# Norm and first projections interleaved by token tile in the opening feed-forward stage of a two-layer encoder

**Profiler page.** One profiled execution on the slowest core, in us unless ns is written; L12 is line 12 of the kernel. 1 busy time (PEld: TensorE's weight loads), 2 busy tenths in 40 slices (PEclk: granted clock), 3 DMA queues, 4 the chain that ended last, 5 costly groups with the idle time before them and its releaser, 6 DMA issues.

```text
span 2879.6 us, 31123 instructions; the slowest of 8 cores (2866.5 to 2879.6 us)
## 1 busy us (share of the span) xinstructions
PE 2631.3 (91%) x12224; PEld 1101.3 (38%) x12224; DVE 1282.5 (45%) x2019; ACT 796.7 (28%) x1147; POOL 329.9 (11%) x340
## 2 busy tenths in 40 slices
PE   5999999788888889999998999999677769999999
PEld 1444444333333234444443444444233323444443
DVE  3234434655555451443345234434678734324444
ACT  4110111355565441001114110012377712110100
POOL 0000000011111000000000000000055610000000
PEclk9999999899999989999998999999889979999999
DMA  5412122010001032212212221121011023121213
GB/s 144 77 31 37 30 45 33 8 30 16 16 19 23 15 52 37 37 27 40 45 23 44 37 37 30 30 44 23 4 21 26 2 52 52 30 42 32 37 30 117
DMA packets 56099, 105.88 MB, mean 37 GB/s; under 512 B 4624, under 2 KB 5776, under 8 KB 55952
## 3 DMA queue, kind: packets, MB, share of 16 engines
q0 software_dynamic: 44288, 83.90, 17.7%
q1 hardware_dynamic: 11664, 19.99, 2.3%
HBM read 179.37 MB, written 8.39 MB: 65 GB/s over the span
## 4 chain that ended last, share of the span: by engine, by line
PE 83%; ACT 8%; DVE 5%; issue 1%; DMA 1%; POOL 1%; SPq 0%; ACTq 0%; DVEq 0%; POOLq 0%
PE ps L288 83%; ACT arena L297 6%; DVE arena L300 3%; ACT L297 1%; DVE arena L304 1%; DMA arena<-xT 1%; POOL arena L304 0%; DVE arena L573 0%; DMA arena<-lru_wout 0%; ACT ps L297 0%; DVE arena L718 0%; SPq L326 0%; DVE arena L308 0%; POOL arena L782 0%; DVE arena L311 0%
## 5 line engine op out<-in xcount | busy, mean ns | idle before, releaser
L288 PE MATMUL ps<-arena 128*128 128x512 bf16 (+6 forms) x12224 | 2631.3, 380 | 244.8 <-ACT arena L297 139.4
L288 PEld LDWEIGHTS ps<-arena 128*128 128x128 bf16 (+2 forms) x12224 | 1101.3, 101 | 1774.3 <-issue 275.0
L297 ACT ACTIVATE arena<-ps 128x512 bf16<-128x512 f32 (+5 forms) x680 | 444.9, 661 | 1774.9 <-PE ps L288 1733.7
L304 DVE TENSOR_TENSOR arena<-arena,ps 128x512 bf16<-128x512 bf16 x352 | 242.0, 687 | 956.1 <-PE ps L288 956.1
L300 DVE SCALAR_TENSOR_TENSOR arena<-ps,arena 128x512 f32<-128x512 f32 (+3 forms) x688 | 503.2, 732 | 220.9 <-PE ps L288 219.1
L297 ACT ACTIVATE arena<-arena 128x512 bf16<-128x512 f32 (+4 forms) x338 | 250.1, 756 | 230.0 <-PE ps L288 127.3
L304 POOL TENSOR_TENSOR arena<-arena 128x512 bf16<-128x512 f32 (+2 forms) x112 | 180.6, 1616 | 475.6 <-PE ps L288 266.8
L300 DVE SCALAR_TENSOR_TENSOR arena<-arena,ps 128x512 bf16<-128x512 f32 (+1 forms) x224 | 167.5, 810 | 76.1 <-ACT ps L297 51.5
L439 POOL DMA_DIRECT2D arena<-ffn_win x88 | 62.5, 712 | 1209.0 <-PE ps L288 1208.1
L304 DVE TENSOR_TENSOR arena<-arena 128x512 bf16<-128x512 bf16 (+3 forms) x188 | 87.3, 476 | 94.5 <-ACT arena L297 92.6
L445 POOL DMA_DIRECT2D arena<-ffn_wout x88 | 47.3, 550 | 509.2 <-PE ps L288 508.5
(11 more groups left out here) (20 smaller groups left out, 78.9 us busy)
## 6 DMA issues: line engine op xcount, KB each, us to landing
arena<-ffn_win POOLq DMA_DIRECT2D x88, 512.0 KB, 5.3
arena<-ffn_wout POOLq DMA_DIRECT2D x88, 256.0 KB, 6.5
arena<-xT SPq DMA_DIRECT2D x32, 256.0 KB, 9.5
outT<-arena SPq DMA_DIRECT2D x32, 256.0 KB, 2.9
arena<-attn_win POOLq DMA_DIRECT2D x8, 768.0 KB, 8.5
arena<-lru_win POOLq DMA_DIRECT2D x8, 512.0 KB, 5.4
arena<-bias_tab SPq DMA_DIRECT2D x8, 256.0 KB, 2.9
arena<-attn_wout POOLq DMA_DIRECT2D x8, 256.0 KB, 4.5
```

The source lines that it names most:

```text
L288: self.P.op("pe", lambda e: e.matmul(out_ap, lhsT, rhs, start=start, stop=stop), reads=reads, writes=[self.ps_t[bank]])
L297: self.P.op("act", lambda e: e.activation(out=out, in_=in_, func=func, **kw), reads=reads, writes=writes)
L304: self.P.op(eng, lambda e: e.tensor_tensor(out=out, in0=in0, in1=in1, op=op), reads=reads, writes=writes)
```

**Timings so far.**

- time, median of 3 runs: 3065.8 us (2877.21, 3065.8, 3173.42)
- profiled execution: time, span: 2881.14 us, 2879.6 us
- TensorE busy: 2631.3 us (91%), 12224 matmuls
- VectorE busy: 1282.5 us (45%)
- ScalarE busy: 796.7 us (28%)
- chain that ended last: TensorE 83%, ScalarE 8%, VectorE 5%, DMA 1%
- TensorE in the first fortieth of the span (72 us): 5 tenths busy
- the same, second and third fortieth: 9 tenths or more

**Computes.**

```python
def rms_norm(x, gain):
    xf = x.astype(jnp.float32)
    y = xf * lax.rsqrt(jnp.mean(xf * xf, axis=-1, keepdims=True) + NORM_EPS)
    return (y * gain.astype(jnp.float32)).astype(x.dtype)

def swiglu_ffn(h, w_in, w_out):
    gate, up = jnp.split(h @ w_in, 2, axis=-1)
    return (jax.nn.silu(gate) * up) @ w_out
...
for layer in range(DEPTH):                 # DEPTH 2, D_MODEL 1024, D_FF 2816, SEQ 2048
    x = x + 0.5 * swiglu_ffn(rms_norm(x, norm_ffn_pre[layer]),
                             ffn_pre_w_in[layer], ffn_pre_w_out[layer])
    h = rms_norm(x, norm_mix[layer])
    # attention (layer 0) or recurrent block (layer 1), then a second feed-forward
```

**Patch.** In the first feed-forward alone, the norm of one token tile is followed by projections: block 0 on tile 0; then blocks 0 and 1 as far as normed tiles allow; then blocks 0, 1 and 2. Each chunk of tile 0 gets its own semaphore. The load of the second weight block waits for the last chunk of tile 0, that of the third for the last chunk of tile 1. The output weights of the first two groups of blocks are loaded after all this, instead of after blocks 0 and 1.

```diff
@@ init
-                                 self.sem_x[t], writes=[self.x_t[c][t]]))
-            for op in grp:
-                op.dma_val = grp[-1].dma_val
+                                 self.sem_x0[c] if t == 0 else self.sem_x[t], writes=[self.x_t[c][t]]))
+            self.x_last.append(grp[-1])
+            if t > 0:
+                for op in grp:
+                    op.dma_val = grp[-1].dma_val
@@ ffn
-        def load_win(j):
+        def load_win(j, extra=()):
...
-                  self.WA_sem[s], writes=[self.WA_t[s]])
+                  self.WA_sem[s], writes=[self.WA_t[s]], extra=extra)
...
+        first_phase = (fi == 0)
         for j in range(3):
-            load_win(j)
-        first_phase = (fi == 0)
+            load_win(j, extra=[self.x_last[j - 1]] if first_phase and j > 0 else ())
         if not first_phase:
             load_wout(0)
             load_wout(1)
-        self.rmsnorm(n)
+            self.rmsnorm(n)
...
-        def UG(gi, jl, j):
+        def UG(gi, jl, j, tiles=range(NT)):
...
-            for t in range(NT):
+            for t in tiles:
...
-            if j + 3 < NF:
+            if j + 3 < NF and NT - 1 in tiles:
                 load_win(j + 3)
-            if first_phase and j < 2:
-                load_wout(j)
...
+        if first_phase:
+            for t in range(NT):
+                self.rmsnorm_tile(n, t)
+                for j in range(min(t + 1, 3)):
+                    UG(0, j, j, range(t, t + 1) if t > j or j == 0 else range(0, t + 1))
+            load_wout(0)
+            load_wout(1)
         for gi, grp in enumerate(groups):
             for jl, j in enumerate(grp):
-                UG(gi, jl, j)
+                if not (first_phase and j < 3):
+                    UG(gi, jl, j)
```

More of the change, by code:

```diff
@@ L253, in __init__ @@
         self.sem_x = [self.P.new_dma_sem() for _ in range(NCH)]
+        self.sem_x0 = [self.P.new_dma_sem() for _ in range(NCH)]
+        self.x_last = []
         self.sem_o = self.P.new_dma_sem()
```

**After the run.** New time over old: 1.005, so close to no change.

| | before | after |
|---|---|---|
| time, median of 7 runs each | 2881.78 us | 2895.08 us |
| ratio of times | | 1.005, 95% interval 1.0036 to 1.0064 |
| profiled execution: time, span | 2881.14, 2879.6 us | 2892.78, 2891.2 us |
| TensorE busy | 2631.3 us | 2642.2 us |
| ScalarE table loads | 41 | 47 |

The kernel became slower by half a per cent, about 13 us. Executions in which half of the chip ran at a lower granted clock (up to 10% longer here with either kernel, up to 15% in the experiments) are left out of every ratio, though not of the medians.

The account below looks back on a forecast made before the run. TensorE was taken to bound the kernel behind the opening; the third block's end, summed from projections and exposed norm work less overlaps, came 8 us later. Counted from the lowest time, 2877.21 us, that gave 2885 us, range 2867 to 3070.

Parts of the forecast that it names:

- figure for the opening: Opening, up to the third weight block being projected: ends at 102 to 104 us instead of 96, 8 us later.
- The first tile: Start of the opening: holding two weight blocks back lands it about 6 us earlier, at some 19 us; norm ends about 27.5.
- The exposed work of each later tile: Opening, tiles 1 to 3: squares, logarithm and exponential, scaling and table loads expose 13 to 14 us, 1.7 us projecting hidden.
- The terms of the sum: Opening: 12 projections, 41 us; start at 22 us; 7 us exposed for tile 0, about 12 for each other tile.
- overlaps: Opening: an unsized deduction from the summed terms, giving the third block's end at 102 to 104 us.
- The table loads: Opening, tiles 1 to 3: counted, without a size of their own, within the 13 to 14 us exposed per tile.
- The premise: Behind the opening: TensorE runs without a break from 51.15 us, 91% busy over the span, so only the opening counts.
- The other side: Opening: first tile lands at 13 us and already loaded weights fill the short gaps, giving 2872 us; no separate chance given.

**Why the prediction was wrong, though its figure for the opening was right.**

The forecast was 2885 us: 8 us of loss in the opening, added to the lowest of three times of the kernel before (2877.21 us), and nothing for all that comes behind. Measured was 2895.08 us against a median of 2881.78, a loss of 13 us (ratio 1.005, interval 1.0036 to 1.0064).

**Main cause: each tile's norm stands in front of TensorE.** In the changed kernel the squares of a tile come behind the SiLU of the projections just issued, and the next projections behind the whole norm. The opening is measured here by the moment when the third weight block has been projected and the next load into its buffer leaves. That moment moved from 96.14 to 103.98 us, although VectorE's scaling of the first tile started 12.5 us earlier (20.09 us instead of 32.59): from there to that moment 20.3 us were lost. With the norm of the next tile issued ahead of the projections, and nothing else altered, it fell to 85.24 us and the ratio to the kernel before to 0.9974. With the new order but the old loads of x and of the weight blocks it rose to 114.63 us and the ratio to 1.0087. So the order is the loss and the loads are a gain smaller than it.

**The figure for the opening was right, its terms were not.** The forecast put the third block's end at 102 to 104 us, 8 us later; it was 103.98, 7.8 us later. Errors in both directions met, which is partly luck:

- The first tile was expected at 19 us and its scaling to end at 27.5; the last chunk's square starts at 17.41 and the scaling ends at 25.45, 2 us earlier.
- The exposed work of each later tile was put at 13 to 14 us, or about 12 without the 1.7 us of projecting hidden in it. For tile 2, TensorE's last projection before the norm ends at about 52.3 us and the scaling at 63.86: 11.5 us, or 9.8 without the eight gate matmuls hidden in it. So this tile was put some 2 us too high. The terms of the sum make 106 us, and the forecast took 2 to 4 us off them as overlaps without naming them; three tiles at 2 us are more than that.
- Not named was TensorE's granted clock, at 0.50 behind each of the three later norms: about 6 us in the opening, an estimate from the spacing of the matmuls, some 4 us more than in the kernel before.
- The table loads were counted in. Six more were executed (47 instead of 41) at 1.283 us each. The Trainium skill, "ScalarE: Activation LUTs", section "Table sets: the hidden batching unit", says to batch calls by table set; the trace agrees that alternating costs loads (33.28 us: between the squares and the logarithm). But with the norm issued a tile ahead four of the six are still executed, and TensorE, once it projects, waits 0.7 us at most.

**The step that failed: nothing was counted behind the opening, and the sum started from the lowest of three times.** The premise was that TensorE runs without a break behind 51.15 us, hardly ever idle. The row that it was read from covers 179 us; in the attention stage of the kernel before TensorE is 7 to 8 tenths busy, as the eighth to the fifteenth of the profile's 40 slices of 72 us show:

```profile
PE   5999999788888889999998999999677769999999
```

The lowest time was 4.6 us below the typical 2881.78 us, so that the 2885 us amounted to a loss of only 3 us. And the opening's 7.8 us leave about 5 us of the 13 to later stages. On the median core more is lost there: its span grew by 18.9 us, of which 7.3 in the opening and 9.2 in the attention stage (timed between the same two VectorE operations in each trace). That stage has a short form (509 to 514 us) and a long one (517 to 523 us, mostly about 521), with a lower granted clock in the long one (0.93 against 0.96 from 600 to 1000 us). The kernel before shows the short form on ten of sixteen cores in two traces, the changed kernel on none of eight.

**What is not settled.** The long form does not come from the changed order of norm and projections: with the loads alone (opening 0.9 us shorter in the median), with extra squares alone (1.8 or 5.7 us longer), and with the norm ahead (9.5 us shorter) all cores take 517 to 523 us as well. Nor is it the length of the opening alone: with the loads alone it lasted 122.1 to 124.4 us, within the 121.5 to 126.1 us of the kernel before, and yet no core was short. Why the unaltered kernel has the short form more often is open.

Nor do the 9 us, as far as the traces show, explain the 5 us of the kernel's time. On core 0, the slowest in the profiled executions of both kernels, the attention stage took 521.7 us before and 520.3 after, while the span grew by 11.6 us, of which 7.8 in the opening. Six extra squares in the kernel before, after which all its cores had the long form, cost some 4 us by the ratio (1.0015), with 1.8 us of them in the opening of the median core: the long form is then worth some 2 us of the time, by an estimate for which the ratio's interval (1.0004 to 1.0026) leaves 0 to 6. The rest of the 5 us is open.

**The other side did not happen.** The forecast's strongest case for a gain, 2872 us, had the first tile land at 13 us and the short gaps filled by weights already loaded. The last chunk's square waited for its transfer until 17.41 us, and the gaps were not filled. The norm issued a tile ahead fills them; the ratio then was 0.9974 (0.9948 to 1.0001), which is not clear of no change.

**What to carry to other kernels.**

When a serial preparation is cut into tiles and interleaved with the main work, issue the preparation of the next tile ahead of the work on this one, on every engine that both use; otherwise each engine's program order turns an overlap into a chain (20 us lost here against 12.5 us won). An earlier first transfer is worth nothing by itself if the main engine waits for the last tile: with the new loads alone the third weight block was done at 96.39 us, with the old ones at 96.14. And take the typical time of the kernel before as the base, with a margin for a granted clock that changes in stages that the change does not touch.

**What the runs showed of the hardware that was not expected.**

- The attention stage, with the same instructions, takes 509 to 514 us on some cores and 517 to 523 us on others, two cores that ran at 0.80 in it left out. In the long form TensorE's granted clock is at its lower level in more stretches (15 to 18 against 10 to 13). A delay of some 2 us before the stage was followed by the long form on all eight cores.
- Two cores of a chip can run for some 125 us at a granted clock of about 0.8 (0.79 on core 2 from 2350 to 2400 us, with 14 extra squares) while a core of the other half has 0.97 in that stretch and core 0 of the same half 0.93.
- Weight blocks held back until a tile of x had landed took 10.5 and 12.4 us from issue to landing, against 5.3 us (median) for all weight blocks of the kernel before: the x transfers went on beside them.
